# Four S5 gate products of the first part, between the sample units of its state-space stage

### Which function is being tuned?

```python
h = _rmsnorm(x, g1) * (1.0 + sc1) + sh1
z = h @ w_in
u_a, u_b, z_ga, z_gb = jnp.split(z, [1024, 2048, 2048 + D_MODEL], axis=-1)
y_a, s_re, s_im = _s5_branch(u_a, h0, ...)      # state space, GELU, GLU
y_b, new_buf = _pool_branch(u_b, buf, ...)      # causal mean pooling
merged = sigmoid(z_ga) * (y_a @ p_a) + sigmoid(z_gb) * (y_b @ p_b)
x = x + gt1 * (merged @ w_o)
```

### What was edited?

Four of the sixteen S5 gate products of part 0 (`ZA_IN_S5 = 4`, blocks 0 to 3) move from the first two steps of the mixer's last half to the sample units of `s5(0)`, one ahead of the outputs of each unit. Their slabs of `w_in` move with them in SP's order, ahead of `w_glu`. ACT reads them through the sigmoid into the first four blocks of `outT[0]`, behind its work for the four chunks and ahead of the Gelu. DVE takes these four gates from there, and counts four more reads of the banks ahead of the mixer. In the steps 0 and 1 of the last half an adaLN product and a slab of `w_proj_a` remain. What is computed is the same.

```diff
--- before.py
+++ after.py
@@ -90,6 +90,7 @@
 TAIL = H0 + 384
 REST_EX, REST_SUMS = H0 + 256, BT + 256
 HID = (HT, E)
+ZA_IN_S5 = 4
 ZA_STAGE = MG + KD * NP[1]
 ZA_KEPT, ZA_SPILLED = 4, 10
 OWN_SUM = E + 4096
@@ -416,6 +417,9 @@
                     whole(w_in, 2 * KD + m)
                     if p == 1:
                         whole(w_in, KD + m)
+                if p == 0:
+                    for m in range(ZA_IN_S5):
+                        whole(w_in, KD + m)
                 for m in range(4):
                     half(w_glu, m)
                 if p == 1:
@@ -434,9 +438,12 @@
                         whole(w_ada, SC2 + m)
                 branch_b_done = used["product_done"].n
                 for i in range(8):
+                    rest = p == 0 and 2 * i >= ZA_IN_S5
+                    if rest:
+                        whole(w_in, KD + 2 * i)
                     if p == 0:
-                        whole(w_in, KD + 2 * i)
                         whole(w_ada, SC2 + 8 + i)
+                    if rest:
                         whole(w_in, KD + 2 * i + 1)
                     half(w_pa, i)
                     if p == 1 and i == 2:
@@ -741,6 +748,7 @@
                     for unit in range(NB):
                         if unit == 1:
                             s5_in(2, NS)
+                        main16(hT[0])
                         s5_out(unit, NS)
 
             def keys_turn():
@@ -782,10 +790,13 @@
                     if p == 0:
                         ada()
                 pe.wait_ge(s["ya_ready"], p + 1)
-                for m in range(8):
+                for i in range(8):
+                    rest = p == 0 and 2 * i >= ZA_IN_S5
+                    if rest:
+                        main16(hT[p])
                     if p == 0:
-                        main16(hT[p])
                         ada()
+                    if rest:
                         main16(hT[p])
                     main8(yaT[p])
                 pe.wait_ge(s["merged_ready"], p + 1)
@@ -1121,17 +1132,22 @@
                     if p == 0:
                         ada(SC2 + i)
                 for i in range(8):
-                    if p == 0:
+                    rest = p == 0 and 2 * i >= ZA_IN_S5
+                    if rest:
                         if i > 1:
                             act.wait_ge(s["piece_done"], pieces.n)
                         read(sig(p, 2 * (i % 2)), ACT.Sigmoid)
+                    if p == 0:
                         ada(SC2 + 8 + i)
+                    if rest:
                         read(sig(p, 2 * (i % 2) + 1), ACT.Sigmoid)
                     for j in range(2):
                         piece_out(p, j)
 
             pairs.n = S5_PAIR
             s5(0)
+            for m in range(ZA_IN_S5):
+                read(outT[0][:, m, :], ACT.Sigmoid)
             mixer(0)
 
             act.wait_ge(s["ada_free"], adas.n)
@@ -1785,10 +1801,12 @@
                     dve.wait_ge(s["za_in"], 16 * len(za_spilled))
                     dve.wait_ge(s["acc_free"], READ_IN_B)
                 for i in range(8):
-                    if p == 0:
+                    rest = p == 0 and 2 * i >= ZA_IN_S5
+                    if rest:
                         acc.step(2)
                     for j in range(2):
-                        gated(2 * i + j, j, sig(p, 2 * (i % 2) + j) if p == 0 else za_gate(2 * i + j))
+                        m = 2 * i + j
+                        gated(m, j, za_gate(m) if p == 1 else sig(p, 2 * (i % 2) + j) if rest else outT[0][:, m, :])
                     if p == 1:
                         steps(AFTER_PB + 2 * (i + 1))
                 pieces.step(32)
@@ -1802,7 +1820,7 @@
                     pf.did(cp(V(KT + 1024 * half + 512, 512), Z))
                 signal("keys_laid")
 
-            acc.n = 2 + KD + KD
+            acc.n = 2 + KD + KD + ZA_IN_S5
             mixer(0)
 
             dve.wait_ge(s["xb_in"], 16)
```

### Where does the old version spend its time?

How to read it: one execution, slowest core, us unless ns; L and a number is a source line. 1 busy time by engine, 2 the same in 40 slices (tenths; PEclk the granted TensorE clock), 3 DMA queues, 4 the chain that set the end, 5 groups by cost and what they waited for, 6 DMA issues and landing times.

```text
span 4007.9 us, 50946 instructions
## 1 busy us (share of the span) xinstructions
PE 3695.4 (92%) x21387; PEld 3119.8 (78%) x21387; DVE 2499.8 (62%) x4074; ACT 301.7 (8%) x767; POOL 748.7 (19%) x627
## 2 busy tenths in 40 slices
PE   6899799999997999999986789999999999999998
PEld 4677577777786888887875678888888888888887
DVE  3319930012389998776888857666666666666665
ACT  1010010011000001101001200000000000000000
POOL 1000000000000222232322223222223222222220
PEclk7899899999998999999998899999999999999999
DMA  9565345465354678997886989999999999999996
GB/s 329 213 250 190 138 151 189 168 253 210 128 197 147 256 279 331 420 378 289 322 325 242 309 314 421 421 421 421 421 419 417 421 421 393 421 421 421 421 401 252
DMA packets 207212, 1256.80 MB, mean 314 GB/s; under 512 B 20183, under 2 KB 56015, under 8 KB 56694
## 3 DMA queue, kind: packets, MB, share of 16 engines
q1 hardware_dynamic: 84631, 611.24, 39.4%
q0 software_dynamic: 85360, 613.98, 37.7%
q10 hardware_dynamic: 36992, 28.31, 2.2%
HBM read 1225.96 MB, written 27.85 MB: 313 GB/s over the span
## 4 chain that ended last, share of the span: by engine, by line
DMA 35%; PE 34%; DVE 25%; issue 5%; POOL 1%; ACT 0%; DVEq 0%; SPq 0%; ACTq 0%; POOLq 0%
DMA arena<-peer_v,arena 21%; PE banks L616 20%; DMA arena<-peer_u,arena 11%; PE banks L913 9%; DVE arena L1333 4%; DVE arena L1343 3%; PE banks L639 2%; PE banks L598 1%; DVE arena L1631 1%; DMA arena<-w_ada 1%; DVE arena L2012 1%; PE banks L942 1%; DMA arena<-x_rows 1%; DVE arena L1863 1%; DVE arena L1856 1%
## 5 line engine op out<-in xcount | busy, mean ns | idle before, releaser
L913 PE MATMUL banks<-arena 128*128 128x256 f32 x8192 | 1801.7, 382 | 65.3 <-DVE arena L2036 37.0
L913 PEld LDWEIGHTS banks<-arena 128*128 128x128 f32 x8192 | 1567.5, 192 | 291.8 <-issue 75.4
L616 PE MATMUL banks<-arena 128*128 128x256 f32 (+1 forms) x6432 | 1518.5, 396 | 14.0 <-DMA arena<-w_out 4.5
L616 PEld LDWEIGHTS banks<-arena 128*128 128x128 f32 x6432 | 1218.2, 191 | 277.0 <-issue 16.9
L1343 DVE SCALAR_TENSOR_TENSOR arena<-arena 128x2048 f32<-128x2048 f32 x285 | 670.1, 2351 | 386.7 <-DMA arena<-peer_v,arena 385.5
L1333 DVE SCALAR_TENSOR_TENSOR arena<-arena 128x2048 f32<-128x2048 f32 x288 | 654.0, 2292 | 170.1 <-DMA arena<-peer_u,arena 163.4
L546 POOL DMA_INDIRECT arena<-peer_u,arena x288 | 416.5, 1446 | 1837.0 <-DVE arena L1333 1167.1
L546 POOL DMA_INDIRECT arena<-peer_v,arena x288 | 307.0, 1066 | 838.9 <-DVE arena L1343 754.1
L1209 ACT ACTIVATE arena<-banks 128x256 f32<-128x256 f32 x128 | 48.8, 384 | 1421.6 <-PE banks L913 1421.6
L1007 ACT ACTIVATE arena<-banks 128x288 f32<-128x288 f32 (+1 forms) x160 | 63.7, 398 | 991.0 <-PE banks L616 952.4
L598 PE MATMUL banks<-arena 128*128 128x128 f32 (+4 forms) x413 | 73.9, 314 | 69.4 <-DVEq L2000 28.8
(11 more groups left out here) (275 smaller groups left out, 1605.7 us busy)
## 6 DMA issues: line engine op xcount, KB each, us to landing
arena<-peer_ut SPq DMA_DIRECT2D x128, 1024.0 KB, 9.3
arena<-peer_vd SPq DMA_DIRECT2D x128, 1024.0 KB, 9.1
arena<-w_ada SPq DMA_DIRECT2D x96, 1024.0 KB, 7.2
arena<-w_in SPq DMA_DIRECT2D x96, 1024.0 KB, 4.9
arena<-w_out SPq DMA_DIRECT2D x32, 1024.0 KB, 9.0
arena<-peer_wq SPq DMA_DIRECT2D x32, 1024.0 KB, 4.9
arena<-w_proj_b SPq DMA_DIRECT2D x16, 1024.0 KB, 6.7
arena<-w_proj_a SPq DMA_DIRECT2D x16, 1024.0 KB, 7.9
```

Of the source, the lines that this page charges most:

```text
L616: last = mm(out, w, src[:, b, :], start=k == 0, stop=k == len(blocks) - 1)
L913: last = mm(dense_out(m), slab16[j][:, k, :], rows[:, k, :], start=k == 0, stop=k == KD - 1)
```

### What were the times without the change?

| | |
|---|---|
| median of three runs | 4015.51 us (4012.32 to 4016.28) |
| profiled execution | 4009.65 us |
| its span, first to last instruction | 4007.9 us |
| PE busy (matmul) | 3695.4 us, 92% |
| DVE busy | 2499.8 us, 62% |
| ACT busy | 301.7 us, 8% |
| mean granted TensorE clock | 0.961 |
| DMA | 1256.80 MB, mean 314 GB/s |

### Faster or slower?

Change in run time: -0.6%.

The changed kernel takes 3991.36 us (median of four runs, 3986.98 to 3995.33) beside 4015.9 us for the kernel before (four runs, 4012.32 to 4017.49): 24.5 us less, a ratio of 0.994 with a 95% interval from 0.9923 to 0.9957. The forecast was 3991. Two more sets of runs of the same kernel gave 3988.99 beside 4013.71 (24.7 less) and 3984.4 beside 4011.05 (26.7 less).

A forecast was written before the change was run, and what follows sets the result against it. PE alone was taken to set the pace in the mixer's second half. -31.10 + 7.68 - 1.0 = -24.4 us gave 3985.2 from the profiled 4009.65; adding 5.9 for the median gave 3991, range 3982 to 4002.

The forecast's parts named there:

- Part 1, the short steps: Mixer's second half: steps 0 and 1 lose two products each, 24.62 to 9.07 us a step, saving 31.10 us.
- Part 2, the stage: Sample units: four products of 7.96 us nearly fit PE's 29.5 us of room; last outputs come 7.68 us late.
- Part 3, the clock: Sample units: products in the gaps leave PE standing under 2 us in all, so granted clock stays 1.00.
- a sign of being wrong (over 8 us): Sample units: the forecast is wrong if the moved products take over 8 us there; 7.96 us each was forecast.
- rival 3: Sample units: clock stays at 0.50, products take 15.92 us each, total +8.4 us, 4024; chance 0.03.
- The transposes: After the last sample outputs: twenty transposes run warm instead of cold, saving 1.0 us, bounds none and 1.8.
- SP, ACT, DVE: Slab transfers, table load and Gelu, and DVE's small instructions cost nothing; Gelu hidden with 1 us to spare.
- no sign against it: Sample units: DVE showing holes before outputs(3), the last unit's outputs, was listed as showing the forecast wrong.
- Rival 2: Sample units: DVE waits for each product, all 31.84 us come on top, gain about 0, 4015; chance 0.04.
- Behind the mixer: After the mixer: nothing tied to absolute time, so the remaining 3180 us are the same work 24 us earlier.
- my own sign: After the mixer: wrong if the distance of 24 us has changed by the first gathers' end.
- rival 1: After the mixer: gathers of peer_u and peer_v fall worse among slabs, half the gain lost, 4003; chance 0.08.

The follow-up runs named there:

- the run with the other order: Changed kernel with s5_in behind the product and, in the two short steps, the w_proj_a slab ahead of the adaLN product; median 3988.11 us.
- the hole filled: Changed kernel plus five small unused matmuls in the hole ahead of s5_in, order and waits kept; median 3987.46 us.
- the runs with three and six: Changed kernel with three, or six, gate products moved into the sample units instead of four; medians 3989.09 us and 3988.31 us.
- the products added: Kernel before plus the four products between the sample units, results unused, all sixteen still made in the mixer; median 4019.43 us.
- products removed: Kernel before with the four gate products left out altogether, sample units unchanged; median 3983.34 us.

### Why was the prediction right, and where it was not?

- *Part 1, the short steps*: -31.10 forecast, -30.39 measured. The step was right, two sizes were not. The 9.07 us from 620.85 to 629.92 that I took for a step of the first half are the first S5 gate product of the second half and its adaLN product; a step of the first half is 9.10 us (611.75, the row below, to 620.85), so the sum should have been 31.04. And I missed that at the seam two adaLN products follow each other, where PE waits 0.6 us for ACT. The run with the other order gave 0.68 us back.

```profile
611.75 7.99 PE banks L616 x32
```

- *Part 2, the stage*: +7.68 forecast. Without the dip it is +7.40 (37.49 us from 473.14 to 510.63 with the hole filled, 30.09 before), as the outputs of a unit hold PE for 0.39 us (497.55 to 497.94) and not the 0.58 that I took; with it +10.63. The arithmetic held: three products fit, the fourth costs what it saves, as the runs with three and six show.
- *Part 3, the clock*: this step failed as it stood. I wrote that PE stands for under 2 us in all, and took 1.00. The two holes, 0.60 and 1.16 us, were as forecast, and the clock fell behind them in all four profiles that had both: two of the change, the one with six and the one with the products added. The second product took 9.70 to 10.96 us in them, which I had named as a sign of being wrong (over 8 us). It costs 3.2 to 3.3 us of distance (317.7 against 314.5 and 314.4). It did not fall with the second filled (one profile), nor with the first alone (0.60 and 0.61 in two profiles with s5_in behind the product), nor with the second alone (one profile). So it is the mechanism of rival 3, for one product in place of four. That the holes bring the fall is likely by this, but that it takes both, and that filling one is what kept the clock up, is not shown: there is one profile of each, and the third of the change kept the clock up with nothing filled. The Trainium skill ("TensorE: Matmul & The Clock Gate", A second HAM failure mode: psum-queue depth-cycling) tells of a kernel that goes round its accumulation banks and in which PE pauses briefly and so often between groups of matmuls that the clock goes up and down. The runs agree in kind, with one fall and one rise behind two pauses; a repeated swing is not shown.

  The traces also show that the clock does not fall at the same place in every execution. Earlier in the stage, between chunks, the clock fell in four of the thirteen profiles (the third of the change, the first with s5_in behind the product, three products, products removed) and stayed at 1.00 in the other nine. The third profile of the change has 0.66 in 390 to 400, the first has 1.00 there:

```profile
390.00:400.00 10.00, 8.50 (x137) 7.16 (x138) 9.69 (x16) 0.46 (x3) 0.00 (x0) 0.66 0.59 211
```

  In these four profiles, and in no other, PE was late when the sample units began: 5.5 to 7.9 us from its last chunk's outputs to DVE's addition, 8.4 in the other nine. A PE that is late does not have to wait for DVE ahead of outputs(0), so it was the earlier fall, by these traces, that took the first hole away in the third profile of the change.
- *The transposes*: -1.0 forecast, -1.32 measured.
- *SP, ACT, DVE*: no cost, as forecast; no DMA wait in the short steps, Gelu done 0.5 us before PE goes on (1 us forecast). DVE's only hole before it has the last outputs is the 10.50 us behind its last unit, which follows from the forecast and is no sign against it, as I had put it. Rival 2, with DVE waiting for each product, is out.
- *Behind the mixer* I had the same work 24 us earlier. That is so in order, not in time: the shown profile went from 20.0 us ahead to 14.5, the second from 20.9 to 17.2, the third from 26.2 to 26.6. By my own sign, a distance that changes behind the mixer, this step was wrong for the shown execution: 3985.2 was forecast for it and 3995.11 measured. The wait for w_out alone lay between 13.95 and 17.86 us. What rival 1 had, part of the gain gone later, is seen in single executions, but not in the medians: they have 24.5, 24.7 and 26.7.

In sum, -21.1 with the dip and -24.4 without it are what the stretch gives, and the medians lie at the second. The -24.4 meets the forecast as three errors cancel (+0.7 in the short steps, -0.3 to -0.4 in the stage, -0.3 in the transposes). How many of the timed runs had the dip was not seen. That the median met 3991 to 0.4 us is chance: in the other two sets the change has 3988.99 and 3984.4, and the kernel before has medians from 4011.05 to 4015.9 in its four sets; and I had added 5.9 us because the profiled execution of before lay below its median, while that of the change lies 3.8 above.

None of the variants that compute the same is faster than the change by more than this scatter, though three of them have a stretch that is 3 to 5 us shorter than in the shown profile of the change.

### What carries over to other kernels?

Work moved to where its engine stands idle was free up to the room there, and the piece that passed it was worth nothing: lay out the order on PE item by item, with the waits, before counting the gain, and stop at the last item that fits. Look at what is left between the items: behind two short holes the clock fell here, and that cost more than their own length; moving s5_in behind the product closed one of them. A gain of 24 us in 4000 is best read on a distance between two instructions of the same trace, since two executions of one kernel lie up to 10 us apart at the end.

### What was not expected of the hardware?

The granted clock fell from 1.00 (2.4 GHz) towards the lower level (0.58 in 485 to 490; in the second profile 0.50, which is 1.2 GHz) although PE had been busy for 3.24 of the 5 us before; what it did there was the outputs of a unit, a hole on either side (0.60 and 1.16 us) and s5_in. In the one profile with ten matmul instructions without a use in the second hole, 1.38 us, the clock stayed up and the stretch was 3.2 us shorter; the third profile of the change, without them and without the first hole, was as short.
